# First expert products with hT stationary and 512 experts moving, and a start of the value quads at dot 72

### Which function is being tuned?

```python
def peer_ffn(t, w_q, sub_keys, u_tab, v_tab):      # t: 256 tokens x 2048
    ...
    s = jnp.einsum('thpd,hpnd->thpn', q, sub_keys)
    sv, si = lax.top_k(s, PEER_TOPK)               # 16 of 128 keys, two halves
    ...
    top_s, pos = lax.top_k(cand_s, PEER_TOPK)
    idx = jnp.take_along_axis(cand_i, pos, axis=-1)
    g = jax.nn.softmax(top_s, axis=-1)

    def expert_chunk(args):
        xc, ic, gc = args
        u = u_tab[ic]
        act = jax.nn.gelu(jnp.einsum('cd,chkd->chk', xc, u).astype(jnp.float32))
        w = (gc * act).astype(xc.dtype)
        return jnp.einsum('chk,chkd->cd', w, v_tab[ic])
```

### What does the change do?

`up(n)` takes hT as the stationary operand and moves 512 experts at a time. Four calls together make four blocks for both token tiles: each call adds four of the 16 chunks of the depth. The result lies as [token, expert], so after each of the first eight quads TensorE transposes four blocks (`turn_rows`, two of them per call), and ScalarE copies them back into the arena. The dense blocks of `peer_u` are laid out anew in memory for this, of the same size. The GELU is applied to a group of four blocks at once. EARLY goes from 80 to 72, so quad k follows gather 72 + 3k. The maps, gate batches and gain rows move back by three quads, and the second products start at quad 29 with 2.5 pairs per quad, not at quad 26 with two.

```diff
-EARLY = 5 * TOPK
-TAIL_QUAD = 58
+EARLY = 72
+TAIL_QUAD = 60
...
+def downs_of(k):
+
+    a, b = (max(0, min(2 * DENSE, (m - DOWN_QUAD) * 5 // 2)) for m in (k, k + 1))
+    return range(a, b)
...
+UP_BANKS = ((4, 5), (0, 1))
+TURNS = DENSE // 2
...
-INDEX_UP = {19: 0, 26: 1}
-WEIGHT_UP = 29
-MAP_QUADS = (6, 16)
-GATE_QUAD = 9
-GAIN_QUAD = 25
-DOWN_QUAD = 26
+INDEX_UP = {18: 0, 25: 1}
+WEIGHT_UP = 28
+MAP_QUADS = (9, 19)
+GATE_QUAD = 12
+GAIN_QUAD = 28
+DOWN_QUAD = 29
...
-DOWN_DOTS = tuple(quad_after(DOWN_QUAD + 8 * j + 7) + 4 for j in range(3))
-INDEX_OUT = {54 + 12 * w: w for w in range(HEADS)}
-INDEX_IN = {66 + 12 * w: w for w in range(HEADS)}
+DOWN_DOTS = (184, 202, 223)
+INDEX_OUT = {46 + 12 * w: w for w in range(HEADS)}
+INDEX_IN = {58 + 12 * w: w for w in range(HEADS)}
...
-WEIGHTS_OUT = {max(18 + 16 * w, 68 + 12 * w): w for w in range(HEADS - 1)}
-WEIGHTS_IN = {max(21 + 16 * w, 78 + 12 * w): w for w in range(HEADS - 1)}
+WEIGHTS_OUT = {max(18 + 16 * w, 60 + 12 * w): w for w in range(HEADS - 1)}
+WEIGHTS_IN = {max(21 + 16 * w, 70 + 12 * w): w for w in range(HEADS - 1)}
...
             def up(n):
 
-                if n >= 2:
-                    pe.wait_ge(s_upgelu, n - 1)
+                g_, part_ = divmod(n, 4)
+                if part_ == 0 and g_ == 1:
+                    pe.wait_ge(s_htok, 4)
+                if part_ == 0 and g_ >= 2:
+                    pe.wait_ge(s_upgelu, TT * (g_ - 1))
                 pe.wait_ge(s_d[d_slot(n)], 16 * turn(d_slot, n))
-                for k in range(KC):
-                    last = mm(bank[DENSE_BANKS[n % 2]][:, 0:TOK], d_rows[d_slot(n)][:, k * P:(k + 1) * P], hT[:, k, :],
-                              start=(k == 0), stop=(k == KC - 1))
+                for i in range(4):
+                    k = 4 * part_ + i
+                    for t in range(TT):
+                        last = mm(bank[UP_BANKS[g_ % 2][t]][:, :], hT[:, k, t * P:(t + 1) * P],
+                                  d_rows[d_slot(n)][:, i * 512:(i + 1) * 512], start=(k == 0), stop=(k == KC - 1))
                 last.then_inc(s_d_used, 1)
+
+            def turn_rows(j):
+
+                if j < 2:
+                    pe.wait_ge(s_secondout, 3 + j)
+                else:
+                    pe.wait_ge(s_turned, j - 1)
+                for b in range(2):
+                    for t in range(TT):
+                        last = nc.tensor.transpose(bank[DENSE_BANKS[j % 2]][:, (b * TT + t) * P:(b * TT + t + 1) * P],
+                                                   arena[:, 2 * j + b, t * P:(t + 1) * P], ident[:, :])
+                last.then_inc(s_turnps, 1)
...
+                if k < TURNS // 2:
+                    for j in (0, 1):
+                        turn_rows(2 * k + j)
...
-                if 0 <= k - DOWN_QUAD < DENSE:
-                    for n in (0, 1):
-                        down_pair(2 * (k - DOWN_QUAD) + n)
+                for n in downs_of(k):
+                    down_pair(n)
...
+            def up(g_):
+                act.wait_ge(s_d_used, 4 * (g_ + 1))
+                for t in range(TT):
+                    fn(arena[:, 4 * g_:4 * g_ + 4, t * P:(t + 1) * P],
+                       bank[UP_BANKS[g_ % 2][t]][:, :].rearrange("p (b n) -> p b n", b=4), ACT.Gelu_apprx_tanh
+                       ).then_inc(s_upgelu, 1)
+
+            def turn_rows(j):
+                act.wait_ge(s_turnps, j + 1)
+                fn(arena[:, 2 * j:2 * j + 2, :], bank[DENSE_BANKS[j % 2]][:, :].rearrange("p (b n) -> p b n", b=2),
+                   ACT.Copy).then_inc(s_turned, 1)
```

More of the change, by code:

```diff
@@ L170 @@
 SELECT_DOTS = {7 * w - 5: w for w in range(1, HEADS)}
-UP_EXP = {1: 4, 5: 5, 9: 6, 13: 7, 18: 8, 22: 9, 27: 10, 31: 11}
-UP_GELU = {3: 0, 11: 1, 20: 2, 28: 3}
+UP_EXP = {2: 4, 7: 5, 11: 6, 15: 7, 20: 8, 24: 9, 29: 10}
+UP_GELU = {4: 0, 9: 1, 18: 2, 28: 3}
 HOT_DOTS = tuple(106 + 3 * b for b in range(GB))
 LAST_JOIN_DOT = 155
-DOWN_DOTS = tuple(quad_after(DOWN_QUAD + 8 * j + 7) + 4 for j in range(3))
-INDEX_OUT = {54 + 12 * w: w for w in range(HEADS)}
-INDEX_IN = {66 + 12 * w: w for w in range(HEADS)}
+DOWN_DOTS = (184, 202, 223)
+INDEX_OUT = {46 + 12 * w: w for w in range(HEADS)}
+INDEX_IN = {58 + 12 * w: w for w in range(HEADS)}
 NORM_DOTS = {max(8 * w - 2, w + 1): w for w in range(HEADS)}
-WEIGHTS_OUT = {max(18 + 16 * w, 68 + 12 * w): w for w in range(HEADS - 1)}
-WEIGHTS_IN = {max(21 + 16 * w, 78 + 12 * w): w for w in range(HEADS - 1)}
+WEIGHTS_OUT = {max(18 + 16 * w, 60 + 12 * w): w for w in range(HEADS - 1)}
+WEIGHTS_IN = {max(21 + 16 * w, 70 + 12 * w): w for w in range(HEADS - 1)}
 def build(nc, xT, cols, rowv, pos, w_ada, w_qkv, w_chunks, gates, keys, dense, peer_u, peer_v, out):
@@ L398, in build @@
         s_upgelu = sem("s_upgelu")
+        s_turnps, s_turned = sem("s_turnps"), sem("s_turned")
         s_gates, s_mapps, s_mapin, s_hot, s_gps2, s_join = (
@@ L839, in expert_map @@
                 else:
-                    pe.wait_ge(s_secondout, 4)
+                    pe.wait_ge(s_turned, TURNS)
                 for i, src in enumerate((chosen[t], gates_tok[t])):
@@ L847, in gate_batch @@
                 if b == 0:
-                    pe.wait_ge(s_upgelu, DENSE)
+                    pe.wait_ge(s_turned, TURNS)
                 if b >= 2:
@@ L861, in second_h @@
                 if q < 2:
-                    pe.wait_ge(s_upgelu, DENSE)
+                    pe.wait_ge(s_upgelu, TT * DENSE // 4)
                 else:
@@ L963, in _ @@
                     row_weight((k + 3) // 4)
-                if k in (50, 54):
+                if k in (50, 55):
                     row_weight((k + 2) // 4)
-                if k == TAIL_QUAD:
+                if k == 4 * HEADS - 5:
                     row_weight(HEADS - 1)
@@ L1158, in dots_gelu @@
                 fn(v, v, ACT.Gelu_apprx_tanh).then_inc(s_gelu, 1)
-            def up(n):
-                act.wait_ge(s_d_used, n + 1)
-                fn(arena[:, n, :], bank[DENSE_BANKS[n % 2]][:, 0:TOK], ACT.Gelu_apprx_tanh).then_inc(s_upgelu, 1)
+            def up(g_):
[8 more added lines that the diff above has]
+                   ACT.Copy).then_inc(s_turned, 1)
             def second_h(q):
@@ L1203, in _ @@
             for n in range(DENSE):
-                up(n)
+                if n % 4 == 3:
+                    up(n // 4)
                 if n in UP_EXP:
@@ L1210, in _ @@
                 second_h(q)
[L1211 to L1218, removed]
+            for k in range(QUADS):
+                for n in range(quad_after(k - 1) if k else EARLY - 2, quad_after(k) if k < QUADS - 1 else GATHERS + 1):
+                    if n - 2 in SELECT_DOTS and SELECT_DOTS[n - 2] > 10:
+                        gate_exp(SELECT_DOTS[n - 2])
+                    if n % TOPK == 0 and 4 * TOPK < n <= GATHERS:
+                        dots_gelu(n // TOPK - 1)
+                if k < TURNS // 2:
+                    for j in (0, 1):
+                        turn_rows(2 * k + j)
+                if k == QUADS // 2 - 1:
+                    for q in range(4):
+                        acc_out(q)
+                if k == GAIN_QUAD:
                     for q in range(4):
                         gain_rows(q)
[L1221 to L1224, removed]
             for q in range(4):
@@ L1770 @@
         "dense": np.concatenate([
-            a["peer_u"][0][0:DENSE * NKEY].reshape(DENSE, NKEY, KC, P).transpose(0, 3, 2, 1).reshape(DENSE, P, D),
+            a["peer_u"][0][0:DENSE * NKEY].reshape(DENSE // 4, 4 * NKEY, 4, 4, P).transpose(0, 2, 4, 3, 1).reshape(DENSE, P, D),
             a["peer_v"][0][0:DENSE * NKEY].reshape(DENSE // 4, 4, NKEY, 4, 512).transpose(3, 0, 2, 1, 4
```

### What does the profiler show before the change?

One profiled execution on the slowest core, in us unless ns is written; L12 is line 12 of the kernel. 1 busy time (PEld: TensorE's weight loads), 2 busy tenths in 40 slices (PEclk: granted clock), 3 DMA queues, 4 the chain that ended last, 5 costly groups with the idle time before them and its releaser, 6 DMA issues.

```text
span 1717.5 us, 18722 instructions
## 1 busy us (share of the span) xinstructions
PE 1334.3 (78%) x6900; PEld 937.9 (55%) x6900; DVE 1195.2 (70%) x2071; ACT 191.7 (11%) x401; POOL 878.8 (51%) x603
## 2 busy tenths in 40 slices
PE   6878997999999999974347676667776667777766
PEld 4437786887888888861013343434443434445532
DVE  7869898876599999997768788864453444434442
ACT  2013664002111111120000000000000000000000
POOL 3401232332244544546678888875555556455652
PEclk8999998999999999996767676788998889889988
DMA  9998887899798889969899999999999999999997
GB/s 380 421 420 312 319 328 296 363 422 364 301 367 344 305 347 386 351 261 393 327 378 372 367 402 386 393 377 407 389 416 403 408 385 408 404 379 405 404 368 307
DMA packets 108084, 633.90 MB, mean 369 GB/s; under 512 B 29130, under 2 KB 29386, under 8 KB 32458
## 3 DMA queue, kind: packets, MB, share of 16 engines
q0 software_dynamic: 73728, 397.69, 58.5%
q1 hardware_dynamic: 34272, 235.09, 34.3%
HBM read 769.84 MB, written 2.10 MB: 449 GB/s over the span
## 4 chain that ended last, share of the span: by engine, by line
DMA 29%; PE 25%; DVE 17%; POOL 15%; issue 13%; ACT 1%; POOLq 0%; DVEq 0%; SPq 0%; ACTq 0%
DMA ada_ring<-in_peer_u,lru_sq 21%; PE ps L830 13%; PE ps L626 9%; DVE ada_ring L1257 6%; DMA ada_ring<-in_w_ada 5%; POOL ada_ring L567 5%; DVE ada_ring L1623 3%; POOL w_ring L589 3%; POOL hT L589 2%; POOL mixedT L589 2%; POOL keys_sb L589 2%; DMA ada_ring<-in_peer_v,sqsum 1%; POOL mixer L589 1%; DMA w_ring<-in_w_chunks 1%; PE ps L798 0%
## 5 line engine op out<-in xcount | busy, mean ns | idle before, releaser
L567 POOL DMA_INDIRECT ada_ring<-in_peer_u,lru_sq x230 | 385.0, 1674 | 362.6 <-DVE picks L1623 286.0
L1623 DVE CUSTOM_DVE_ANT_0 ada_ring<-ada_ring,first 128x2048 f32<-128x2048 f32 x128 | 290.1, 2290 | 308.1 <-DMA ada_ring<-in_peer_u,lru_sq 308.1
L927 PE MATMUL ps<-keys_sb,mixer 128*32 128x512 f32 x248 | 158.7, 801 | 158.7 <-DMA w_ring<-in_peer_v,sqsum 158.7
L1623 DVE CUSTOM_DVE_ANT_0 ada_ring<-ada_ring,silu_row 128x2048 f32<-128x2048 f32 x102 | 230.2, 2288 | 62.7 <-DMA ada_ring<-in_peer_u,lru_sq 62.7
L927 PE MATMUL ps<-hT,mixer 128*32 128x512 f32 x496 | 158.8, 799 | 145.3 <-DMA mixedT<-in_peer_v,sqsum 145.3
L1257 DVE CUSTOM_DVE_ANT_0 ada_ring<-ada_ring,silu_row 128x2048 f32<-128x2048 f32 x96 | 226.4, 2369 | 31.6 <-DMA ada_ring<-in_w_ada 30.6
L895 PE MATMUL ps<-mixer,w_ring 128*128 128x256 f32 x1024 | 229.4, 382 | 5.8 <-DVE x2T L1663 5.8
L895 PEld LDWEIGHTS ps<-mixer,w_ring 128*128 128x128 f32 x1024 | 192.0, 190 | 50.4 <-issue 18.0
L626 PE MATMUL ps<-hT,w_ring 128*128 128x256 f32 x960 | 214.8, 384 | 3.2 <-DMA w_ring<-in_w_chunks 2.4
L626 PEld LDWEIGHTS ps<-hT,w_ring 128*128 128x128 f32 x960 | 183.1, 193 | 30.2 <-DMA w_ring<-in_w_chunks 2.8
L927 PEld LDWEIGHTS ps<-hT,mixer 128*32 128x32 f32 x496 | 39.6, 141 | 244.6 <-issue 244.6
(11 more groups left out here) (262 smaller groups left out, 1697.8 us busy)
## 6 DMA issues: line engine op xcount, KB each, us to landing
ada_ring<-in_w_ada SPq DMA_DIRECT2D x96, 1024.0 KB, 9.0
w_ring<-in_dense SPq DMA_DIRECT2D x55, 1024.0 KB, 8.9
w_ring<-in_w_chunks SPq DMA_DIRECT2D x48, 1024.0 KB, 9.4
w_ring<-in_w_qkv SPq DMA_DIRECT2D x16, 640.0 KB, 11.1
mixer<-in_dense SPq DMA_DIRECT2D x9, 1024.0 KB, 9.1
ada_ring<-in_peer_u,lru_sq POOLq DMA_INDIRECT x230, 12.7
x2T<-in_xT SPq DMA_DIRECT2D x1, 2048.0 KB, 8.1
first<-in_gates SPq DMA_DIRECT2D x1, 1024.0 KB, 14.2
```

What stands on the lines that cost most here:

```text
L567: g.indirect_dma_start(u_rows[u_slot(n)], None, peer_u, bass.IndirectOffsetOnAxis(ap=u_idx[:, n:n + 1], axis=0), bounds_check=NKEY * NKEY ...
L927: last = mm(bank[ACC_BANKS[q]][g_ * GROUP:(g_ + 1) * GROUP, :], value_w[w % 2][:, at_:at_ + GROUP], v_rows[quad_set(k) * 4 + g_][:, q * 51 ...
L1623: v.tensor_tensor_reduce(u_rows[slot], u_rows[slot], h_token[t], 1.0, 0.0, ALU.mult, ALU.add, dots[t][:, m:m + 1]).then_inc(s_u_used, 1)
```

### What were the times without the change?

| | before |
|---|---|
| median of 3 runs | 1730.35 us (1729.54 to 1731.55) |
| profiled execution | 1719.41 us, span 1717.5 us |
| TensorE busy | 1334.3 us (78%) |
| VectorE busy | 1195.2 us (70%) |
| GpSimd busy | 878.8 us (51%) |
| gathers (software queue) | 397.69 MB, 58.5% of 16 DMA engines' span |
| other loads (hardware queue) | 235.09 MB, 34.3% |
| all DMA | 633.90 MB, mean 369 GB/s |
| `up` products (line 830) | 1024 records, first at 537.6 us, last at 759.2 us |

### What was expected?

It took TensorE to bound the first products and the DMA engines, at about 400 GB/s, nearly all behind them. 1730.35 us plus 15.5, less 3, plus 1.5 gave 1744 us, with 1731 to 1758 us in 8 of 10 cases.

### What happened to the run time?

New time over old: 1.0631, so slower.

| | before | after |
|---|---|---|
| median | 1729.94 us (1726.70 to 1731.55, 4 runs) | 1837.28 us (1835.53 to 1838.15, 4 runs) |
| profiled execution's span | 1717.5 us | 1833.7 us |
| share of DMA time, gathers and other loads | 58.5% + 34.3% | 55.4% + 32.3% |

The changed kernel is slower by 6.3%: the ratio is 1.0631, with a 95% interval of 1.0614 to 1.0649. That is 107 us.

The account below looks back on a forecast made before the run.

Parts of the forecast that it names:

- blocked queue: In front of quad 0, GpSimd stands to 757 us, eight gathers are held back, and 6.2 MB cost 15.5 us later.
- the operands: First products with hT stationary: a call takes 6.83 us, not 6.92, a gain of 3 us over 32 calls.
- the rest: Behind the first quads, later dots for pairs opening a group and fewer value gathers for the tail add 1.5 us.
- a pair that opens a new group waits for a later dot than before: Second products, at the start of a group: a longer wait, counted within the 1.5 us added.
- fewer value gathers are left for the tail: End of the kernel: fewer value gathers remain there, counted within the 1.5 us added.
- the added work fits beside the DMA: Transposes and 2.5 pairs per quad fit beside the DMA, as TensorE is 31 of 40 us busy.
- The other side that was named: Wide moving blocks stream faster, first products end near 720 us, the DMA gap closes: about 1715 us; faster had chance 0.14.

### Why was the prediction right in its direction and wrong in its size?

Forecast were 14 us more (15.5 for a blocked queue, less 3 for the operands, plus 1.5 for the rest); measured were 107 us more. The main cause of the 107 us is the order of the work, not the new operands. With hT stationary, the transposes and the copies, but the old order (save one expert map two quads later), the kernel takes 1725.1 us against 1726.5 for the kernel before, a ratio of 0.9995. Starting the quads at dot 72 and doing 2.5 pairs of second products per quad moved TensorE's and GpSimd's lists of work against VectorE's, and at four places an engine then stood behind something that came later than before. Undone one by one, these gave 31.1 us (gate batches), 33.5 us (boundaries of the second products), 21.2 us (last quads) and 9.9 us (first quads), each uncertain by some 4 us; undone together they gave 93.4 us and left the kernel at 1743.9 us. The rest, about 1% of the time, is in part open.

**What the operands bring: next to nothing, as forecast, but by a sum that does not add up.** It said that 512 moving columns stream no faster than 256, so that the first products would gain 3 us and end near 757 us. They ended at 758.6 us, a call in 6.87 us where it had been 6.91, so the gain was about 1 us. The forecast took 0.427 us for a record of 512 columns from one step of the early projection, which has eight records of 512 columns and four of 256 in 4.54 us. Less 0.16 us for its end, that is 4.38 us for ten times 512 columns, or 0.438 us, and a call of 7.0 us with no gain at all. The measured 6.87 us are 0.429 us per record, so the figure that was used lay close by luck. The Trainium skill, in "FP8 and Floating Point Precision", section "TensorE Precision Notes", gives true FP32 four passes through the array. An estimate from that page at 2.4 GHz (granted clock 1.00) is 512 x 4 / 2.4 = 853 ns for a matmul of 512 columns; the trace agrees, with 6.87 us for eight, or 859 ns.

**The blocked queue in front of quad 0: right in mechanism, nearly right in size.** It was forecast that GpSimd would stand from 717 to 757 us, and cost 15.5 us. The trace has 38.0 us of standing, from 721.4 to 759.4, a DMA share of 0.32, and a lag of 16 us at 270 MB. With the first quads put behind gather 80 only 9.9 us came back, as VectorE then stood 10.6 us for the first head's weights, which TensorE makes only behind first product 28. That second reason in the same place had been passed over. With the old order put back, the share is 0.70 again.

**The rest of the schedule: this is the step that failed.** The forecast allowed 1.5 us for everything behind the first quads: for pairs that open a new group and for the tail. The runs measured 86 us there (31.1 + 33.5 + 21.2). In particular:

- The gate batches were not named in the forecast, so their move by three quads was put at nothing without a reason. It does not keep pace exactly. The quads begin 8 dots earlier and the batches come three quads, or 9 dots, later in the quads' order: batch b's quad is issued behind gather 108 + 3b, where it had been 107 + 3b, while VectorE's part stayed at dot 106 + 3b. VectorE waits there for a product that TensorE makes behind the previous quad. One dot less of lead made it wait, so it freed no slots, so GpSimd stood 58.7 us for dots in that stretch, and the DMA engines ran dry in part (share 0.82 at 1080 to 1120 us). With VectorE's part one dot later the kernel took 1806.2 us.
- The boundaries were seen ("a pair that opens a new group waits for a later dot than before") and priced at a part of 1.5 us. With 2.5 pairs per quad pair 16 stands in the same quad as pair 15, quad 35, issued behind gather 177; TensorE there waits for an addition that VectorE does behind dot 184. Before, the addition came behind dot 183 and pair 16 in the next quad, behind gather 182. TensorE stood 73.0 us at three boundaries (5.8 us before), and the loaded quads stood behind it. With two pairs per quad and the additions placed to match, the wait was 4.2 us and the kernel took 1803.8 us; the lower rate and the place of the boundaries were not tried apart.
- The tail was seen ("fewer value gathers are left for the tail"), but not its reason. Quads advance by three dots each and a head's four quads by 12, while a head's dots take 16. So the quads' weights come ever closer, and a start 8 dots earlier meets that at the end: quad 56 is issued behind gather 240, and its head's weights are written behind dot 245. TensorE stood 53.4 us for weights (1.4 us before). With the last quads set back to where they had been it stood 5.2 us, and the kernel took 1816.1 us.

The forecast reasoned that the added work fits beside the DMA, as TensorE is busy 31 of 40 us. The work does fit: with the old order the new operands cost nothing. But a wait is not work. A wait of TensorE stays hidden only until GpSimd comes to a quad whose slots are not free: a quad that can't be consumed frees none, and in the queue of GpSimd the later gathers of `peer_u` stand behind it. At the first boundary TensorE stood 29.9 us, from 1337.7 us on; GpSimd stood from 1357.2 us on, and the DMA share was 1.00 at 1340 to 1360 us and 0.16 in the 20 us behind. The Trainium skill, in "Perfetto Trace Analysis", section "Optimization Strategy", advises finding the gaps on the engine that one works on, and then the semaphore behind each. By that rule, the trace agrees: the DMA share by stretch leads to all four places here, with 0.32 in front of quad 0, 0.82 in the gate batches, 0.16 at the first boundary, and 0.38 at 1740 to 1760 us, near the end.

**The other side that was named**, that wide moving blocks stream faster and end the first products near 720 us, did not come about, as their end at 758.6 us shows.

### What carries over to other kernels?

Where several engines run down fixed lists and meet at semaphores, write down for every meeting point how many steps of lead each side has, and work these leads out again when one list moves: a lead that is one step too short costs at every turn, here 31 us over 16 gate batches. An engine with idle time is not therefore free to wait, when what it waits with holds the buffers that the saturated engine needs. When bytes are the same, laying two traces side by side by bytes moved shows in which stretch the time was lost.

### What did the runs show that was not expected?

- Long standing can hide under "issue": the 37.97 us of GpSimd in front of quad 0 are put down to it, though by the program the queue waited there for TensorE's last first product, which ended at 758.56 us.
- Single effects added up closely: 95.7 us one by one against 93.4 us together, with some 4 us of uncertainty on each. A likely reason, which was not tested by itself, is that each stretch in which the DMA engines are idle is lost for itself where they bound the time.
- Of TensorE's 73.0 us at the boundaries 33.5 came back, and of its 53.4 us for the weights 21.2: two fifths to a half of the waiting was loss. At the first boundary the rest was covered by gathers that GpSimd still issued: the DMA share was 1.00 for most of TensorE's wait.
